# Two tiles of a gather-bound PEER layer: some v rows are read by other groups of partitions and mixed there through a matrix; one dot is moved ahead of the lookups; warming products are left out

## What was changed

The 128 partitions are taken as 16 groups of 8 by four bits of their number (`ENGINE_BITS`). After the lookups, a product with `engine_sum` gives for each partition how many skipped picks its group has above or below the mean of the groups. For tiles 28 and 29 up to 8 partitions of a group with few skips ("gives") are matched one to one with partitions of groups with many ("takes"): the giver's v row is not read to its own partition but to the taker's, in a spare buffer, and mixed there by the mixing matrix carried over by a product with `moves`. u and v of these two tiles come by gathers of their own. Tile 3's dot and mixing stand ahead of the lookups' readings and the first turn of the token rows. The six warming products are gone, and tile 4's dots are in the order of the other tiles.

```diff
@@ -135,6 +136,7 @@
           + [("uv", k) for k in range(2)] + [("wo", k) for k in range(KT)] + [("pq", k) for k in range(KT)])
 N_LOADS = len(STREAM)
 LATE = (TILES - 2, TILES - 1)
+GIVEN = (TILES - 4, TILES - 3)
 
 
 
...
@@ -230,6 +238,11 @@
                   for array in (prob, square, resid, spread.rearrange("p j n -> p (j n)"), qp[:, 512:1024],
                                 rows_sb[:, D:D + 512]) for n in range(2)]
         table = tap[:, :, :].rearrange("p c t -> p (c t)")[:, 0:N_KEYS]
+        flat_y, flat_oc = y[:, :, :].rearrange("p c t -> p (c t)"), oc[:, :, :].rearrange("p c t -> p (c t)")
+        engine_sum, order = flat_y[:, 0:P], flat_y[:, P:2 * P]
+        taking_order, moves = flat_oc[:, 0:P], flat_oc[:, P:2 * P]
+        code = mixC[:, :, :].rearrange("p c t -> p (c t)")[:, 0:N_KEYS + 1]
+        full_mixing, moved_mixing = reuse(mixA[:, :, :].rearrange("p i n -> p (i n)"), (len(GIVEN), T), (len(GIVEN), T))
         h1_rows = rows_sb[:, 0:D]
         wide_places = ([ckv[:, t, :] for t in range(3)] + [qp[:, n * 512:(n + 1) * 512] for n in range(2)]
                        + [rows_sb[:, D:D + 512]])
...
@@ -320,6 +338,7 @@
             return ring[:, PLACE[kind, k] % RING, 0:width]
 
         spare_slot = ring[:, RING - 1, :]
+        moved_v = (moved_first, spare_slot)
 
         def key1(n):
             return key_place(n)[:, 0:N_KEYS]
...
@@ -417,7 +436,7 @@
                 pool.indirect_dma_start(o, None, source, bass.IndirectOffsetOnAxis(ap=index, axis=0),
                                         bounds_check=pieces * N_KEYS * N_KEYS - 1, oob_is_err=False).then_inc(done, 16)
 
-            for g in range(LATE[0]):
+            for g in range(GIVEN[0]):
                 if g == 0:
                     pool.wait_ge(rows_ready, 1)
                 elif g == KEPT:
@@ -426,14 +445,21 @@
                 gather(pair(g), 1, rows[:, g:g + 1], gathered[g % PAIRS])
 
             pool.wait_ge(rows_ready, 3)
+            for i, g in enumerate(GIVEN):
+                wait_pair_free(pool, g)
+                gather(slot("u", g), 2, late_rows[:, i:i + 1], gathered[g % PAIRS])
+                gather(slot("v", g), 2, late_rows[:, 4 + i:5 + i], given_v_landed[i])
+            gather(moved_v[0], 2, late_rows[:, 10:11], moved_v_landed[0])
             for i, g in enumerate(LATE):
                 wait_pair_free(pool, g)
-                gather(slot("u", g), 2, late_rows[:, i:i + 1], late_u_landed[i])
-            gather(slot("v", LATE[0]), 2, late_rows[:, 2:3], next_to_last_v_landed)
-            gather(slot("v", LATE[1])[:, 0:D // 2], 4, late_rows[:, 3:4], last_v_landed[0])
+                gather(slot("u", g), 2, late_rows[:, 2 + i:3 + i], late_u_landed[i])
+            pool.wait_ge(used["u"], LAST_OWNER + 1)
+            gather(moved_v[1], 2, late_rows[:, 11:12], moved_v_landed[1])
+            gather(slot("v", LATE[0]), 2, late_rows[:, 6:7], next_to_last_v_landed)
+            gather(slot("v", LATE[1])[:, 0:D // 2], 4, late_rows[:, 7:8], last_v_landed[0])
             for h in range(2):
                 lo = (2 + h) * D // 4
-                gather(slot("v", LATE[1])[:, lo:lo + D // 4], 8, late_rows[:, 4 + h:5 + h], last_v_landed[1 + h])
+                gather(slot("v", LATE[1])[:, lo:lo + D // 4], 8, late_rows[:, 8 + h:9 + h], last_v_landed[1 + h])
 
         @block.tensor
         def _(pe):
...
@@ -790,6 +816,12 @@
             def turn_token_rows(turn):
 
                 pe.wait_ge(token_rows_ready, 1 if turn < 2 else 2)
+                if turn == 4:
+                    pe.wait_ge(sides_known, 2)
+                elif turn == 5:
+                    pe.wait_ge(sides_known, 3)
+                elif turn == 6:
+                    pe.wait_ge(rows_ready, 3)
                 if turn:
                     pe.wait_ge(token_rowsT_copied, turn)
                 for i in range(*TURNS[turn]):
...
@@ -800,9 +832,7 @@
 
             def spread_partner_h1(i):
 
-                if i == 1:
-                    pe.wait_ge(partner_read, 1)
-                elif i:
+                if i:
                     pe.wait_ge(used["u"], OWNERS[i - 1] + 1)
                 pe.wait_ge(token_rowsT_copied, 1 + next(n for n, turn in enumerate(TURNS) if i < turn[1]))
                 for j in range(J):
...
@@ -816,6 +846,44 @@
                     pe.wait_ge(partner_gated, i)
                 mm(ps[3][:, 0:P], token_rowsT(i)[0:T, :], token_gates[0:T, :], start=True, stop=True
                    ).then_inc(gates_turned, 1)
+
+            def sum_excess():
+
+                pe.wait_ge(token_rowsT_copied, 4)
+                pe.wait_ge(sides_known, 1)
+                mm(ps[2][:, 0:1], engine_sum, skips[:, :], start=True, stop=True).then_inc(sides_summed, 1)
+
+            def rank_sides():
+
+                pe.wait_ge(token_rowsT_copied, 5)
+                pe.wait_ge(sides_known, 2)
+                mm(ps[2][:, 0:1], order, gives[:, :], start=True, stop=True)
+                mm(ps[2][:, P:2 * P], ones[:, :], taking_order, start=True, stop=True).then_inc(sides_summed, 1)
+
+            def move_row_numbers():
+
+                pe.wait_ge(token_rowsT_copied, 6)
+                pe.wait_ge(sides_known, 3)
+                mm(ps[2][:, 0:len(GIVEN)], moves, near_rows[:, :], start=True, stop=True).then_inc(sides_summed, 1)
+
+            def move_mixing(n):
+
+                if n == 0:
+                    pe.wait_ge(partner_gated, N_OWNERS)
+                else:
+                    pe.wait_ge(used["u"], LAST_OWNER + 1)
+                pe.wait_ge(full_mixing_ready, n + 1)
+                mm(ps[3 + n][:, 0:T], moves, full_mixing[:, n, :], start=True, stop=True).then_inc(sides_summed, 1)
+
+            def mix_moved_rows(n):
+
+                pe.wait_ge(moved_copied, n + 1)
+                pe.wait_ge(moved_v_landed[n], 16)
+                v = moved_v[n].rearrange("p (q j n) -> p j q n", q=4, j=J)
+                for j in range(J):
+                    mm(out_most[rows_of(j), :], moved_mixing[:, n, :], v[:, j, 0:3], start=False, stop=False)
+                for j in range(J):
+                    mm(out_rest[rows_of(j), :], moved_mixing[:, n, :], v[:, j, 3:4], start=False, stop=False)
 
             def mix_rows(g):
 
...
@@ -826,11 +894,19 @@
                         turn_gates(i + 1)
                     if i % 4 == 1 and i // 4 + 2 < len(TURNS):
                         turn_token_rows(i // 4 + 2)
+                    if i == 6:
+                        sum_excess()
+                    elif i == 10:
+                        rank_sides()
+                    elif i == 14:
+                        move_row_numbers()
                     pe.wait_ge(mixing_joined, i + 1)
                 else:
                     pe.wait_ge(mixing_ready, g + 1)
                 if g in LATE:
                     pe.wait_ge(next_to_last_v_landed, 16)
+                elif g in GIVEN:
+                    pe.wait_ge(given_v_landed[g - GIVEN[0]], 16)
                 else:
                     wait_gathered(pe, g)
                 for j in range(J):
...
@@ -852,18 +928,21 @@
             for i in range(N_ENTRIES):
                 look_up(i)
             mix_rows(2)
+            mix_rows(3)
 
             pe.wait_ge(lookup_read, N_ENTRIES)
             turn_token_rows(0)
             spread_partner_h1(0)
-            mix_rows(3)
             pe.wait_ge(token_gates_copied, 1)
             turn_gates(0)
             turn_token_rows(1)
-            for g in range(OWNERS[0], LATE[0]):
+            for g in range(OWNERS[0], GIVEN[0]):
                 mix_rows(g)
-            for n in range(WARM_MATMULS):
-                mm(ps[2][:, 0:W // 2], ident, h1_alpha[:, 0:W // 2], start=True, stop=True)
+            for n, g in enumerate(GIVEN):
+                move_mixing(n)
+                mix_rows(g)
+            for n in range(len(GIVEN)):
+                mix_moved_rows(n)
             mix_rows(LATE[0])
 
 
...
@@ -1008,11 +1087,23 @@
                     act.wait_ge(partner_gated, g - OWNERS[0] + 1)
                     nc.scalar.activation(partner_weight[:, g:g + 1], acted[:, g, 1:2], ACT.Copy,
                                          scale=partner_gate[:, g:g + 1]).then_inc(partner_weighted, 1)
-                nc.scalar.activation(weight[:, g:g + 1], acted[:, g, 0:1], ACT.Copy, scale=gate[:, g:g + 1]
+                if g == GIVEN[0]:
+                    act.wait_ge(sides_known, 4)
+                own_gate = given_gate[:, g - GIVEN[0]:g - GIVEN[0] + 1] if g in GIVEN else gate[:, g:g + 1]
+                nc.scalar.activation(weight[:, g:g + 1], acted[:, g, 0:1], ACT.Copy, scale=own_gate
                                      ).then_inc(weighted, 1)
-                act.wait_ge(weighted, g + 1)
+                act.wait_ge(weighted, g + 1 + sum(n < g for n in GIVEN))
                 nc.scalar.activation(mixing[:, g, :], same_token[:, 0:T], ACT.Copy, scale=weight[:, g:g + 1]
                                      ).then_inc(mixing_ready, 1)
+
```

(114 more changed lines are left out.)

## What the kernel has to compute

```python
best_s, best_c = lax.top_k(cand, PEER_TOPK)
...
idx = i1 * N_KEYS + i2
g = jax.nn.softmax(best_s, axis=-1)
u = expert_u[idx]
a = jax.nn.gelu(jnp.einsum('thkd,td->thk', u, xb).astype(jnp.float32), approximate=False)
w = (g * a).astype(xb.dtype)
return jnp.einsum('thk,thkd->td', w, expert_v[idx])
```

## Where the time went without the edit

| what | before |
|---|---|
| median of the runs | 430.3 us |
| the profiled execution's own time | 428.41 us |
| its span, slowest core (5) | 426.5 us |
| spans of the 8 cores | 418.8 to 426.5 us |
| busy, share of the span: PE, DVE, ACT, POOL | 78%, 52%, 18%, 13% |
| bytes moved by the core's DMA, mean rate | 137.94 MB, 323 GB/s |
| gathers (software queue) | 61.43 MB in 5056 packets |

### Its profile

How to read it: one execution, slowest core, us unless ns; L and a number is a source line. 1 busy time by engine, 2 the same in 40 slices (tenths; PEclk the granted TensorE clock), 3 DMA queues, 4 the chain that set the end, 5 groups by cost and what they waited for, 6 DMA issues and landing times.

```text
span 426.5 us, 5690 instructions; the slowest of 8 cores (418.8 to 426.5 us)
## 1 busy us (share of the span) xinstructions
PE 334.8 (78%) x2276; PEld 166.2 (39%) x2276; DVE 222.8 (52%) x508; ACT 78.6 (18%) x217; POOL 56.3 (13%) x44
## 2 busy tenths in 40 slices
PE   2999999999978899978787766877586786757545
PEld 1444444444434475214334654723242333323123
DVE  4434000000361310121094695989999999999572
ACT  2532000000412120000030325022121223121122
POOL 1000000000000000000005100010342334435300
PEclk9999999999988755887585676775967859686568
DMA  8999999999999999999999999999999999999930
GB/s 227 333 338 340 340 339 347 337 329 341 342 343 341 334 343 291 323 345 337 344 339 361 337 335 353 340 340 344 363 303 336 341 341 346 340 341 346 336 148 30
DMA packets 16251, 137.94 MB, mean 323 GB/s; under 512 B 2230, under 2 KB 2614, under 8 KB 4414
## 3 DMA queue, kind: packets, MB, share of 16 engines
q1 hardware_dynamic: 10832, 75.77, 52.5%
q0 software_dynamic: 5056, 61.43, 41.8%
q10 hardware_dynamic: 336, 0.37, 0.3%
HBM read 142.99 MB, written 0.26 MB: 336 GB/s over the span
## 4 chain that ended last, share of the span: by engine, by line
PE 50%; DMA 17%; issue 16%; DVE 14%; ACT 2%; DVEq 0%; ACTq 0%; POOLq 0%
DMA ring<-in_w_pq 9%; PE psum L490 7%; PE psum L498 7%; DMA ring<-in_peer_uv,rows 6%; PE psum L671 4%; PE psum L457 4%; DVE ring L1356 3%; PE psum L480 3%; PE psum L657 3%; DVE ring L1369 2%; PE psum L515 2%; PE psum L769 2%; DMA square<-in_rows 2%; PE psum L724 2%; PE psum L541 2%
## 5 line engine op out<-in xcount | busy, mean ns | idle before, releaser
L417 POOL DMA_INDIRECT ring<-in_peer_uv,rows x30 | 44.5, 1482 | 330.9 <-PE psum L724 224.2
L837 PE MATMUL psum<-ring,hT 128*32 128x384 f32 x248 | 36.1, 665 | 29.9 <-DVE hT L1386 19.1
L1356 DVE SCALAR_TENSOR_TENSOR ring<-ring,keep,rows_sb 128x2048 f32<-128x2048 f32 x23 | 54.0, 2349 | 7.3 <-DMA ring<-in_peer_uv,rows 7.3
L1369 DVE SCALAR_TENSOR_TENSOR ring<-ring,psum 128x2048 f32<-128x2048 f32 x23 | 52.6, 2289 | 1.1 <-issue 1.0
L1192 DVE COPY qp<-psum 128x512 f32<-128x512 f32 x1 | 0.7, 692 | 71.4 <-PE psum L515 71.4
L498 PE MATMUL psum<-ring,hT 128*128 128x512 f32 x64 | 34.9, 626 | 0.0
L490 PE MATMUL psum<-ring,hT 128*64 128x512 f32 x128 | 31.4, 636 | 0.0
L724 PE MATMUL psum<-ring,qpT 128*32 128x256 f32 x256 | 23.4, 519 | 10.0 <-DMA ring<-in_w_pq 9.3
L809 PE MATMUL psum<-rows_sb,ckv 32*128 32x512 f32 x96 | 18.5, 849 | 10.7 <-DVE ring L1369 9.7
L1356 DVE SCALAR_TENSOR_TENSOR ring<-ring,rows_sb 128x2048 f32<-128x2048 f32 x8 | 18.2, 2284 | 8.7 <-DMA ring<-in_peer_uv,rows 8.7
L1005 ACT ACTIVATE acted<-dot 128x2 f32<-128x2 f32 (+1 forms) x32 | 6.5, 204 | 87.2 <-DVE ring L1369 69.8
(11 more groups left out here) (302 smaller groups left out, 497.3 us busy)
## 6 DMA issues: line engine op xcount, KB each, us to landing
ring<-in_w_ch SPq DMA_DIRECT2D x16, 1024.0 KB, 20.0
ring<-in_w_wo SPq DMA_DIRECT2D x16, 1024.0 KB, 26.3
ring<-in_w_pq SPq DMA_DIRECT2D x16, 1024.0 KB, 24.8
ring<-in_w_b SPq DMA_DIRECT2D x8, 1024.0 KB, 17.3
ring<-in_w_kvq SPq DMA_DIRECT2D x8, 960.0 KB, 19.4
ring<-in_w_uq SPq DMA_DIRECT2D x3, 768.0 KB, 15.5
ring<-in_x_all SPq DMA_DIRECT2D x2, 1024.0 KB, 9.3
ring<-in_w_uk SPq DMA_DIRECT2D x2, 1024.0 KB, 10.6
```

The lines of the kernel that those rows point to most:

```text
L417: pool.indirect_dma_start(o, None, source, bass.IndirectOffsetOnAxis(ap=index, axis=0), bounds_check=pieces * N_KEYS * N_KEYS - 1, oob_is_ ...
L837: mm(out_most[rows_of(j), :], mixing[:, g, :], v_part(g, j, 0, 3), start=False, stop=False)
L1356: ins = nc.vector.scalar_tensor_tensor(out=spare_slot if owner else slot("u", g), in0=slot("u", g), scalar=1.0 if g < KEPT else keep[:, g: ...
L1369: nc.vector.scalar_tensor_tensor(out=o, in0=slot("u", g), scalar=1.0, in1=partner_h1, op0=ALU.mult, op1=ALU.mult, accum_out=dot[:, g, 1:2] ...
```

## A guess before measuring

Unequally loaded DMA engines and a full VectorE were taken to bound the end; dots ending 4.5 us earlier, TensorE perhaps giving one back, gave core 5 4 to 5 us, others about 3, 4 in all: 426.3 us, range 422.5 to 430.5.

## On the chip

Change in run time: -1.4%.

The changed kernel took 424.24 us, median of 5 runs (423.24 to 430.83); before it was 430.3 us. The ratio is 0.9855, with a 95% interval of 0.9815 to 0.9895: some 6 us less. On a second chip it took 424.7 us, a ratio of 0.9825 (0.9783 to 0.9866). The ratios leave out the executions in which the cores of one die had a lower clock and took longer, here that of 430.83 us.

A forecast was written before the change was run, and what follows sets the result against it.

The forecast's parts named there:

- The DMA engines were unequally loaded at the end, and tile 29's dot waited for them: End of core 5: DMA share 0.72 in 403:411, 0.08 in 411:420; tile 29's dot idles 2.54 us for its gather.
- Its size, 4 to 5 us on core 5 and about 3 on others: Last dots: even loads let them end near 411, not 415.7; core 5 gains 4 to 5 us, others about 3.
- Tile 3's dot fills a gap and part of it comes back later: VectorE: the dot fills a 4.20 us gap; part of its 2.3 us returns as a later turn of token rows.
- About 2.3 us of the warming products lie on the path: TensorE at the end: 5.04 us of warming products go, of which about 2.3 us (416.57 to 418.91) are on the path.
- The short operations make VectorE some 2 us later at tile 27: VectorE where full: about twenty added operations, at most 0.35 us each, some 3 us, delay tile 27 by about 2 us.
- Core 5 gains more than the others, and the slowest of them sets the time: Across cores: core 5 gains 4 to 5 us, others, idling less for stragglers, about 3; the slowest sets 4 us in all.

## Review

### Why the prediction was right in its sum, and which steps missed

The kernel was predicted to take 426.3 us and took 424.24 us (ratio 0.9855, 0.9815 to 0.9895): direction and range held, the size was 4 us where about 6 were measured. The sum was nearly right, but not all of its terms were: 2.3 us of warming products brought nothing measurable, and a dot that was counted as little brought 2.3 to 3.4 us. These misses pull opposite ways, so that the total came near is in part luck. Two causes of similar size make up the gain: the moved v rows, which even out the DMA engines at the end, and tile 3's early dot, which keeps the DMA queue from running dry at about 300 us and so pays for a part of what it brings. The missing warming products give nothing that can be measured.

- **The DMA engines were unequally loaded at the end, and tile 29's dot waited for them.** Right. Before, the DMA share of core 5 was 0.72 in 403:411 and tile 29's dot started at 408.68 after 2.54 us of idling; after, it is 0.93, and the dot starts at 403.28 without a wait. With nothing given away and all else as changed, the kernel took 426.97 us (ratio 0.9905, 0.9876 to 0.9934) and the waits were back: 2.68, 1.72 and 0.52 us ahead of the dots of tiles 29, 30 and 31 on core 5. Over the eight cores the median idle time ahead of the dots of tiles 28 to 31 was 5.0 us before, 4.8 us with nothing given away, and 2.6 and 1.1 us in the two profiles of the changed kernel. The DMA page of the Trainium skill (DMA: Bandwidth & Descriptors, "The descriptor swizzle") has each engine of a 128-partition transfer write eight partitions, by a formula whose classes are the kernel's groups of eight. By that rule equal skips for each group mean equal loads. The trace agrees as far as a mean over the 16 engines can, as giving by these groups took the share in 412:414 from 0.41 to 0.10.
- **Its size, 4 to 5 us on core 5 and about 3 on others.** Too large for what giving adds to the early dot, 0.5 to 0.8% (0.9905 against 0.9855 and 0.9825), 2 to 3.5 us. With the early dot taken out of the changed kernel, the rest still took 1.1% off (427.03 us, ratio 0.9887, 0.9846 to 0.9928), about 5 us, and of that rest only giving showed a gain of its own. So the two gains overlap, and the size of this one depends on what stands beside it. The single core came out as forecast and more, its last products 5.7 us earlier (414.69, not 420.38), but that holds the early dot as well.
- **Tile 3's dot fills a gap and part of it comes back later.** This is the step that failed, by its size: it was counted as a little lead for VectorE, and it was worth 3.4 us alone and 2.3 us within the changed kernel. The kernel before with that part alone took 427.21 us (ratio 0.9922, 0.9891 to 0.9953), and the changed kernel with that part undone 427.03 us against 424.7 us on the same chip, each of its seven runs above each of the six. The prediction took the DMA engines for full up to 403 us by late stretches of core 5, which had a share of 0.93 in 300:305 too. On core 4 the share was 0.49 in 300:305, on cores 1 and 6 0.64 and 0.66, because the ring's pairs came free too late for the next gather; with the early dot alone all eight were at 0.98 to 1.03 there. The slowest core makes the time, so a gap that hits some cores in each execution costs. But the gap closed is 0.8 us of DMA time for a mean core (1.4 us within the changed kernel), and the mean core's span fell by 2.1 us (2.3 us). The rest isn't traced.
- **About 2.3 us of the warming products lie on the path.** Wrong for the time: the kernel before without them took 430.93 us (ratio 0.9999, 0.9969 to 1.0029). A part of it was there, as the time from tile 31's dot to the last products fell from 6.2 to 5.2 us in the median of the cores, but it didn't show in the slowest core's time. In their place tile 30's products waited for their v rows and ran at the low clock, 1.51 us for eight and not 0.85 on core 5.
- **The short operations make VectorE some 2 us later at tile 27.** Right by its cost: 2.0 us between tile 5 and tile 26. But 3.3 us had been won before that, so on core 5 tile 26 ended at the same moment (396.56 against 396.60), and the dots at the end waited only for rows (0.60, 0.52 and 1.39 us ahead of three of the last four).
- **Core 5 gains more than the others, and the slowest of them sets the time.** Held: core 5's span went from 426.5 to 420.6 us, and core 0 was the slowest, at 424.8 us. The reason wasn't foreseen: core 0 had a dip of its DMA share in the middle (0.65 in 280:285, 0.74 in 300:305), not stragglers at the end.

What stays open: how the gain divides to better than 0.3%, since each interval is that wide to either side and giving was taken out on another chip than the dot; what the early dot brings beyond the closed gap; and why core 0 came to its first dots late (265.59 us, where core 5 was there at 258.64). That u comes ahead of v in tiles 28 and 29, that more gathers and matrices are run and that the warming products are missing gave no gain that shows: with nothing given away, all of it together with the early dot stands at 0.9905, the early dot alone at 0.9922.

### What to carry to other kernels

A mean DMA share near 1 on one core says nothing about the others: when gathers wait for ring slots, look at every core's share in short stretches right after the slots' consumer starts, where one dot moved ahead of a wait was worth about as much as a whole scheme of evening out. When indices are skipped, look for a share that falls early and has a long foot at the end. Here it went away when skips were evened out over groups of partitions with a permuting product. Before counting on a gain from leaving out filler work, ask what stands right behind it: here the next products had to wait 1.62 us for their rows on core 5 and then ran at the lower clock.

### What the hardware showed that was not expected

A gather's time on GpSimd is not its own. It took 0.99 us in most places and 2 to 3 us in others. In the timeline of core 5 of the changed kernel, dots and gathers:

```profile
397.74 2.35 DVE L1465 SCALAR_TENSOR_TENSOR ring<-ring,keep,rows_sb 128x2048 f32<-128x2048 f32 x1 [0.82 <-DMA ring<-in_peer_uv,rows]
...
400.87 2.35 DVE L1465 SCALAR_TENSOR_TENSOR ring<-ring,keep,rows_sb 128x2048 f32<-128x2048 f32 x1 [0.60 <-DMA ring<-in_peer_uv,late_rows]
```

```profile
398.69 2.26 POOL L436 DMA_INDIRECT ring<-in_peer_uv,late_rows  x1 [0.27 <-issue]
401.23 2.86 POOL L436 DMA_INDIRECT ring<-in_peer_uv,late_rows  x1 [0.27 <-issue]
```

The first gather ends at 400.95, 0.86 us after the dot that runs from 397.74 to 400.09; the second at 404.09, 0.87 us after the dot that ends at 403.22. Of 130 gathers on the eight cores of this profile that started within such a dot, 121 ended 0.85 to 0.88 us after the dot's end. The nine others took 0.99 us, and each started within 0.1 us of the dot's start or end. So a gather issued while such a dot runs is held until the dot's end. The 94 gathers that started within a partner dot, which has one input in PSUM, all took 0.98 to 0.99 us. The Trainium skill (SBUF — State Buffer, "Who interferes with whom") says that a VectorE instruction with two SBUF inputs contends with a GpSimd instruction that reads SBUF; this trace agrees, for the dots that hold a gather read both a ring slot and the token's row. At the end of the kernel it cost nothing that shows, since a last gather issued 6.1 us earlier on core 5 did not make the kernel faster.

And the clock could do without warming products: in the changed kernel core 5's PEclk was 1.00 (2.4 GHz) in 412:414 without them; TensorE had been busy for 2.00 us of 408:410 at 0.50 (1.2 GHz) and for 1.78 us of 410:412, in which it rose to 0.93, with the moved products in their place. With nothing given away, TensorE on core 5 idled for 3.53 us up to 410.35, and PEclk was still 0.50 in 412:414.
